# State-space set-up before the q, k, v projection, the projected tiles spread through the stage, and a fill moved under the merge

## What was changed

The set-up products and the `ws` transposes now stand ahead of the first projected tile. Tiles 0 and 1 follow the S products of the first direction, tiles 2 to 4 those of the second, tile 5 the y products, tile 6 the first turn of y and tile 7 the second. Other PSUM banks are used for y, `resp` goes to the space of `bb`, T0 is filled between the two directions, and the rotary groups are tiles 0 to 3, 4 to 5 and 6 to 7. ScalarE's stream is put in the same order. The 28 MB fill is issued when the attention is finished, at the start of the merge.

```diff
@@ -211,7 +211,7 @@
         xs = ws
         t0 = ssmT[:].rearrange("p c t -> p (c t)").rearrange("p (g m) -> p g m", g=GROUPS)
         wrot = rope[:].rearrange("p a i d -> p (a i d)").rearrange("p (r j b) -> p r j b", r=2, j=PAIRS)
-        resp = rope[:].rearrange("p a i d -> p (a i d)")[:, 0:2 * SSM].rearrange("p (d n) -> p d n", d=2)
+        resp = bb[:].rearrange("p r q c -> p r (q c)")
         stage = ublk[:].rearrange("p g s c -> p (g s c)").rearrange("p (t n) -> p t n", t=STEP)
 
         flat = vp[:].rearrange("p r q e c -> p (r q e c)")
@@ -589,9 +589,6 @@
                 f(ublk[:, :, k, :], psum[:, 2 + k % 2, 0:SSM].rearrange("p (g c) -> p g c", c=CH), ACT.Copy)\
                     .then_inc(S("u_taken"), 1)
 
-            act.dma_start(y_rows.rearrange("(b p) d -> p b d", p=P)[:, MAIN:MAXB, :], bcast(const[:, 0:D], 1, MAXB - MAIN))\
-                .then_inc(S("y_tail_set"), 16)
-
             for q in range(4):
                 act.wait_ge(S("Ut_ready"), q + 1)
                 f(Ug[:, 4 * q:4 * q + 4, :], psum[:, 4 + q % 2, :], ACT.Copy).then_inc(S("Ug_taken"), 1)
@@ -611,15 +608,16 @@
                 for h in range(HEADS + KV):
                     own.add(f(sqj[:, h], qk[:, i, HD * h:HD * h + HD], ACT.Square, accum_out=qkss[:, 0, i, h:h + 1]))
 
-            def root_qk(half):
-
-                ts = slice(NT // 2 * half, NT // 2 * half + NT // 2)
-                own.wait()
-                f(qkss[:, 1, ts], qkss[:, 0, ts], ACT.Sqrt, scale=1.0 / HD, bias=EPS).then_inc(S("qkroot"), 1)
-
-            act.wait_ge(S("tile_set"), 3)
-            for i in range(2):
+            def root_qk(lo, hi):
+
+                own.wait()
+                f(qkss[:, 1, lo:hi], qkss[:, 0, lo:hi], ACT.Sqrt, scale=1.0 / HD, bias=EPS).then_inc(S("qkroot"), 1)
+
+            def qkv(i):
+
                 take_qkv(i)
+                act.wait_ge(S("qkv_taken"), i + 1)
+                square_qk(i)
 
             act.wait_ge(S("resp_ready"), 1)
             f(resp, psum[:, 4:6, 0:SSM], ACT.Copy).then_inc(S("resp_taken"), 1)
@@ -627,33 +625,34 @@
                 d, r, q = k // 4, k // 2 % 2, k % 2
                 act.wait_ge(S("ws_ready"), k + 1)
                 f(ws[:, d, r, 4 * q:4 * q + 4, :], psum[:, 6 + k % 2, :], ACT.Copy).then_inc(S("ws_taken"), 1)
-            act.wait_ge(S("qkv_taken"), 2)
-            for i in range(2):
-                square_qk(i)
-            for i in range(2, NT):
-                take_qkv(i)
-                act.wait_ge(S("qkv_taken"), i + 1)
-                square_qk(i)
-                if i % 4 == 3:
-                    root_qk(i // 4)
+            act.wait_ge(S("tile_set"), 3)
+            for i in range(5):
+                qkv(i)
+                if i == 3:
+                    root_qk(0, 4)
 
             for q in range(4):
                 act.wait_ge(S("y_ready"), q + 1)
-                b = 2 * (q % 2)
+                b = 4 + 2 * (q % 2)
                 f(yg[:, 4 * q:4 * q + 4, :].rearrange("p (k h) b -> p h k b", h=2),
                   psum[:, b:b + 2, 0:2 * NBLK].rearrange("p h (k b) -> p h k b", k=2), ACT.Gelu_apprx_tanh)\
                     .then_inc(S("y_taken"), 1)
+            qkv(5)
+            root_qk(4, 6)
             for q in range(4):
                 act.wait_ge(S("yk_ready"), q + 1)
                 o = ytok.rearrange("p s (g c) -> p g s c", c=CH)[:, 4 * q:4 * q + 4]
-                i_ = psum[:, 2 + q % 2, :].rearrange("p (g s c) -> p g s c", g=4, s=STEP)
+                i_ = psum[:, 6 + q % 2, :].rearrange("p (g s c) -> p g s c", g=4, s=STEP)
                 f(o, i_, ACT.Copy).then_inc(S("yk_taken"), 1)
+            qkv(6)
             for k in range(4):
                 hh, q = k // 2, k % 2
                 act.wait_ge(S("yT_ready"), k + 1)
                 o = yT[:, hh, :].rearrange("p (b s) -> p s b", s=STEP)[:, 4 * q:4 * q + 4, :]
                 i_ = psum[:, 4 + k, :].rearrange("p (s b) -> p s b", s=4)
                 f(o, i_, ACT.Copy).then_inc(S("yT_taken"), 1)
+            qkv(7)
+            root_qk(6, 8)
             act.wait_ge(S("qk_ready"), NT)
             for i in range(NT):
                 tok = slice(P * i, P * i + P)
@@ -690,6 +689,8 @@
 
 
             act.wait_ge(S("O_taken"), 2 * HEADS)
+            act.dma_start(y_rows.rearrange("(b p) d -> p b d", p=P)[:, MAIN:MAXB, :], bcast(const[:, 0:D], 1, MAXB - MAIN))\
+                .then_inc(S("y_tail_set"), 16)
 
             def weights_hi(f_):
                 act.wait_ge(S(f"ld_m{f_ % 2}"), 16 * (f_ // 2 + 1))
@@ -1028,15 +1029,18 @@
                      [t4[k][:, 0:DP * n].rearrange("p (q n) -> p q n", n=n) for k in range(2)])
                 n *= 2
 
-            dve.wait_ge(S("ld_ssm"), 48)
-            dve.wait_ge(S("T0_ready"), 16 * (2 * STEP - 1))
-            for g in range(GROUPS):
-                own.add(v.scalar_tensor_tensor(out=t0[:, g, :].rearrange("p (t c) -> p t c", t=STEP),
-                                               in0=ident.rearrange("p (t c) -> p t c", t=STEP),
-                                               scalar=dskip[:, g:g + 1], in1=stage[:, :, CH * g:CH * g + CH],
-                                               op0=ALU.mult, op1=ALU.add))
-            own.wait()
-            v.engine_nop().then_inc(S("T0_taken"), 1)
+            def fill_t0():
+
+                dve.wait_ge(S("ld_ssm"), 48)
+                dve.wait_ge(S("T0_ready"), 16 * (2 * STEP - 1))
+                for g in range(GROUPS):
+                    own.add(v.scalar_tensor_tensor(out=t0[:, g, :].rearrange("p (t c) -> p t c", t=STEP),
+                                                   in0=ident.rearrange("p (t c) -> p t c", t=STEP),
+                                                   scalar=dskip[:, g:g + 1], in1=stage[:, :, CH * g:CH * g + CH],
+                                                   op0=ALU.mult, op1=ALU.add))
+                own.wait()
+                v.engine_nop().then_inc(S("T0_taken"), 1)
+
             for d in range(DIRS):
 
                 dve.wait_ge(S("S_ready"), d + 1)
@@ -1074,6 +1078,8 @@
                 tt(xim, xim, tb[:, :, keep], ALU.add)
                 own.wait()
                 v.engine_nop().then_inc(S("X_ready"), 1)
+                if d == 0:
+                    fill_t0()
 
             def heads(ap):
                 return ap.rearrange("p (h d) -> p h d", d=HD)
@@ -1096,15 +1102,14 @@
                 if m == 0:
                     tsc(rope[:, 0], rope[:, 0], scale, ALU.mult)
                     tsc(rope[:, 1], rope[:, 1], scale, ALU.mult)
-            for half in range(2):
-                ts = slice(NT // 2 * half, NT // 2 * half + NT // 2)
-                if half:
-                    dve.wait_ge(S("qk_ready"), NT // 2)
-                dve.wait_ge(S("qkroot"), half + 1)
-                own.add(v.reciprocal(qkss[:, 2, ts], qkss[:, 1, ts]))
-                own.wait()
-
-                for i in range(NT // 2 * half, NT // 2 * half + NT // 2):
+            for group, (lo, hi) in enumerate(((0, 4), (4, 6), (6, 8))):
+                if group:
+                    dve.wait_ge(S("qk_ready"), lo)
+                dve.wait_ge(S("qkroot"), group + 1)
+                own.add(v.reciprocal(qkss[:, 2, lo:hi], qkss[:, 1, lo:hi]))
+                own.wait()
+
+                for i in range(lo, hi):
                     if i >= 1:
                         dve.wait_ge(S("qk_ready"), i)
                     for m, (at, n) in enumerate(((0, HEADS), (QW, KV))):
@@ -1649,10 +1654,6 @@
                         ins = mm(psum[:, bank, 0:n], xnT[:, c, P * i:P * i + P], wqkv[:, c, at:at + n],
                                  start=(c == 0), stop=(c == NC - 1))
                 ins.then_inc(S("qkv_ready"), 1)
-            pe.wait_ge(S("ld_wqkv"), 16)
-            project(0)
-            project(1)
-
             pe.wait_ge(S("vp_ready"), 1)
             pe.wait_ge(S("Ug_taken"), 4)
             for j in range(PAIRS):
@@ -1678,6 +1679,7 @@
 
             pe.wait_ge(S("resp_taken"), 1)
             pe.wait_ge(S("ws_taken"), 8)
+            pe.wait_ge(S("ld_wqkv"), 16)
             for d in range(DIRS):
                 if d:
                     pe.wait_ge(S("S_taken"), d)
@@ -1688,10 +1690,9 @@
                             ins = mm(psum[ST * gg:ST * gg + ST, 4 + 2 * r + j // 4, P * (j % 4):P * (j % 4) + P],
                                      ws[:, d, r, j, ST * gg:ST * gg + ST], u_, start=True, stop=True)
                 ins.then_inc(S("S_ready"), 1)
-                for i in range(2 + 3 * d, 5 + 3 * d):
+                for i in ((0, 1), (2, 3, 4))[d]:
                     project(i)
 
-            pe.wait_ge(S("qkv_taken"), NT)
             pe.wait_ge(S("X_ready"), DIRS)
             pe.wait_ge(S("T0_taken"), 1)
             for q in range(4):
@@ -1699,7 +1700,7 @@
                     pe.wait_ge(S("y_taken"), q - 1)
                 for half in range(2):
                     j = 2 * q + half
```

(8 more changed lines are left out.)

## The program it belongs to

```python
xn = rmsnorm(h, g_mix[i])
proj = xn @ w_in[i]
q, k, v, u, gate_a, gate_s = jnp.split(proj, IN_SPLITS, axis=-1)      # 512, 128, 128, 256, 1024, 1024
q = axial_rope(rmsnorm(q.reshape(B, L, N_HEADS, HEAD_DIM), q_norm[i]), row_ang, col_ang)
k = axial_rope(rmsnorm(k.reshape(B, L, N_KV_HEADS, HEAD_DIM), k_norm[i]), row_ang, col_ang)
attn = block_attention(q, k, v)
ssm = s5_branch(u, a_re[i], a_im[i], log_dt[i], b_re[i], b_im[i], c_re[i], c_im[i],
                d_skip[i], w_glu[i], b_glu[i])
merged = (jax.nn.sigmoid(gate_a) * (attn @ w_attn_up[i])
          + jax.nn.sigmoid(gate_s) * (ssm @ w_ssm_up[i]))
h = h + merged @ w_out[i]
h = h + moe(...)                                    # 64 experts of width 128, top 8, one shared
...
def s5_branch(...):                                 # 16 groups of 16 channels, 64 complex states each
    ...
    for d in range(N_DIR):                          # one scan forward, one backward
        ...
    y = jax.nn.gelu(y.reshape(B, L, SSM_WIDTH))
    y = y * jax.nn.sigmoid(y @ w_glu.astype(f32) + b_glu.astype(f32))
```

## Baseline

| what | value |
|---|---|
| median of 3 runs | 1674.32 us (1673.51 to 1677.72) |
| the profiled execution's own time | 1685.19 us |
| its span | 1683.5 us, mean granted clock 0.959 |
| TensorE matmuls busy | 1548.5 us (92%) |
| VectorE busy | 791.1 us (47%) |
| ScalarE busy | 442.5 us (26%) |
| chain that ended last | PE 70%, DVE 14%, DMA 9% |
| fill of `y_rows` | 28672 KB, 78.1 us to landing |

### Its profile

One profiled execution on the slowest core, in us unless ns is written; L12 is line 12 of the kernel. 1 busy time (PEld: TensorE's weight loads), 2 busy tenths in 40 slices (PEclk: granted clock), 3 DMA queues, 4 the chain that ended last, 5 costly groups with the idle time before them and its releaser, 6 DMA issues.

```text
span 1683.5 us, 19966 instructions
## 1 busy us (share of the span) xinstructions
PE 1548.5 (92%) x7698; PEld 1047.4 (62%) x7698; DVE 791.1 (47%) x1312; ACT 442.5 (26%) x897; POOL 239.2 (14%) x337
## 2 busy tenths in 40 slices
PE   6999779999899999979988789999999999973997
PEld 5776554544467667668844356676677677643765
DVE  6649856667541211143277722322322322336895
ACT  4133443333331110132201012222222222222443
POOL 1000000000000000000000032222322232227540
PEclk9989889999999999999989899999999999996999
DMA  6593000000030010033260489999999999859881
GB/s 248 201 398 126 1 1 1 1 1 35 1 119 35 35 69 35 0 135 128 101 275 0 149 335 401 386 381 373 344 371 378 343 371 364 305 222 327 290 294 51
DMA packets 72031, 321.09 MB, mean 191 GB/s; under 512 B 12608, under 2 KB 14976, under 8 KB 61312
## 3 DMA queue, kind: packets, MB, share of 16 engines
q1 hardware_dynamic: 31344, 180.32, 28.3%
q0 software_dynamic: 33408, 110.13, 17.3%
q10 hardware_dynamic: 7184, 29.36, 4.4%
HBM read 241.09 MB, written 89.13 MB: 196 GB/s over the span
## 4 chain that ended last, share of the span: by engine, by line
PE 70%; DVE 14%; DMA 9%; issue 3%; SPq 2%; POOL 1%; ACT 1%; POOLq 0%; DVEq 0%; ACTq 0%
PE psum L1974 12%; PE psum L1992 7%; PE psum L1787 7%; DMA y_rows<-lp 6%; PE psum L1834 5%; PE psum L1850 3%; PE psum L1848 3%; PE psum L1849 3%; PE psum L1961 3%; PE psum L1810 2%; PE psum L1630 2%; PE psum L1811 2%; PE psum L1911 2%; PE psum L1873 2%; PE psum L2043 2%
## 5 line engine op out<-in xcount | busy, mean ns | idle before, releaser
L1974 PE MATMUL psum<-wexp,xgT 128*32 128x256 f32 (+1 forms) x2176 | 296.5, 386 | 6.9 <-DMA wexp<-in_w_exp 6.9
L1974 PEld LDWEIGHTS psum<-wexp,xgT 128*32 128x32 f32 (+1 forms) x2176 | 229.7, 149 | 85.5 <-issue 38.8
L568 ACT ACTIVATE lp<-psum 128x512 f32<-128x512 f32 (+1 forms) x164 | 70.1, 437 | 374.0 <-PE psum L1974 187.2
L1992 PE MATMUL psum<-wexp,lp 128*32 128x512 f32 (+1 forms) x544 | 156.8, 609 | 0.0
L1787 PE MATMUL psum<-pexp,vaug 128*128 128x512 f32 x256 | 132.7, 599 | 0.0
L876 DVE TENSOR_TENSOR sg<-sg,psum 128x512 f32<-128x512 f32 x32 | 20.6, 684 | 202.3 <-ACT sg L568 202.3
L1510 DVE COPY lp<-psum 128x512 f32<-128x512 f32 x82 | 56.5, 689 | 121.9 <-DMA y_rows<-lp 101.6
L568 ACT ACTIVATE pexp<-psum 128x512 f32<-128x512 f32 x128 | 76.4, 597 | 139.7 <-PE psum L1811 139.7
L1848 PE MATMUL psum<-xh,wh 128*128 128x512 f32 x256 | 106.0, 414 | 0.0
L1504 DVE COPY lp<-psum 128x128 f32<-128x128 f32 x82 | 24.0, 292 | 168.9 <-PE psum L1980 168.9
L1161 DVE TENSOR_REDUCE smax<-psum 128x1 f32<-128x1024 f32 x64 | 78.1, 1222 | 47.9 <-PE psum L1773 47.9
(11 more groups left out here) (295 smaller groups left out, 2553.1 us busy)
## 6 DMA issues: line engine op xcount, KB each, us to landing
wexp<-in_w_exp SPq DMA_DIRECT2D x72, 1536.0 KB, 9.8
y_rows<-lp POOLq DMA_DIRECT2D x82, 512.0 KB, 10.6
y_rows<-const ACTq DMA_DIRECT2D x1, 28672.0 KB, 78.1
wm<-in_w_merge SPq DMA_DIRECT2D x8, 1408.0 KB, 5.9
htile<-in_x SPq DMA_DIRECT2D x8, 512.0 KB, 3.7
h_rows<-htile SPq DMA_DIRECT2D x8, 512.0 KB, 2.6
hn_rows<-hntile SPq DMA_DIRECT2D x8, 512.0 KB, 2.6
wpg<-in_w_ple_gate SPq DMA_DIRECT2D x16, 256.0 KB, 11.7
```

Source lines behind the costliest of these rows:

```text
L568: return nc.scalar.activation(out_, in_, func, **kw)
L1974: ins = mm(psum[own_rows, 2 + b, 0:2 * F], xgT[:, b, c, own_rows], wexp[:, slot, 2 * F * c:2 * F * c + 2 * F], start=(c == 0), stop=(c == ...
L1992: ins = mm(psum[own_rows, 4 + 2 * b + nh, :], hidT[:, b, own_rows], wexp[:, slot, at:at + HALF], start=True, stop=True)
```

## A guess before measuring

The prediction took TensorE's stream, with three tiles behind the scans, to bound the stage: last tile ready near 216 us, 11 us later, attention equally later, the fill counted as nothing. Likeliest was 1685 us, range 1678 to 1691.

## Timing with the edit

Change in run time: +0.86%.

| | median us | runs | ratio to before |
|---|---|---|---|
| before | 1675.62 (1673.51 to 1678.29) | 5 | |
| changed | 1689.49 (1684.40 to 1694.07) | 5 | 1.0086, 95% interval 1.0064 to 1.0107 |

The changed kernel is 0.86% slower, 13.9 us by the medians.

The account below looks back on a forecast made before the run.

Parts of the forecast that it names:

- VectorE starts about 20 us sooner and ends the scans near 150.: VectorE, freed of two tiles of 10.4 us each ahead of the set-up, starts near 85 us, ends scans near 150.
- Three tiles behind the scans make TensorE the bound.: TensorE's stream behind the scans: y to 164 us, tile 5 174.5, tile 6 192, second turn 194, tile 7 near 204.5.
- The first turn of y stops on two PSUM banks, which ScalarE drains only after its work on tile 5.: TensorE's first turn waits for ScalarE's tile 5 copy, squares, root (3.9 us) and table load (1.3), ending near 182 us.
- Behind tile 7, the last, come 3.9 us to the root and 0.4 + 2 x 3.6 us on VectorE.: After tile 7, root and two VectorE rotations make the last tile ready near 216 us, 11 us later than before.
- The 28 MB fill of `y_rows` counts for nothing in either place.: The fill's 78 us transfer under the merge, whose weights are needed some 40 us after issue, removes and adds no time.
- The forecast's way to about 1672 us: Strongest opposite case: full-clock set-up, shorter waits, last tile at 195 us, stage end 207, cheaper start; no separate chance given.

## Looking back

### Why the prediction was right in direction and size, and where its sum was short

**The main cause.** Three of the eight projected q, k, v tiles were put behind VectorE's scans, with y and its two turns between them. That made TensorE's stream, and behind it the last tile's squares, root and rotation, the bound of a stage that VectorE had set. The last tile's projection ended at 212.4 us instead of 175.5, and k could be started at 223.9 instead of 204.9. With these three tiles and ScalarE's work on them put back ahead of y, and everything else of the change kept, the kernel took 1672.63 us against 1673.12 for the kernel before (ratio 0.9988, 0.9969 to 1.0006), where the change measured 1.0086 (1.0064 to 1.0107).

TensorE does the same work in both orders, so the cost isn't more work. In the traces of the two, 24.3 us apart at the start of k, the change's TensorE stream ends 15.2 us later (212.4 against 197.2). It waits 3.44 us for the scans and 4.95 us for PSUM banks, runs at half clock behind both waits, took 16.1 us for the set-up products where the other took 14.5, and reached this stage 2.6 us later in that execution. The remaining 9.1 us stand behind it: 11.5 us of ScalarE and VectorE work on the last tile, which the other order does beside y, in place of 2.4 us until the copies of the turned y were done. This split is read from one execution of each; only the whole is shown by the times.

**The forecast.** It said slower, 1685 us, in a range of 1678 to 1691. Measured were 1689.49 us beside 1675.62 for before: inside the range, and 13.9 us of loss where 11 were forecast. The time came nearer than the stage did, and that is luck: the last rotated tile was forecast near 216 us and came at 223.9, 19.1 us later than before instead of 11. Some of that lateness did not arrive in the time. At the attention's first matmul it was 17.7 us and at the merge's 15.4, with a higher granted clock at the start and at the end of the attention stage (0.87 and 0.89 against 0.77 and 0.77), which the forecast did not have.

**VectorE starts about 20 us sooner and ends the scans near 150.** Direction right, size short: it started 15.9 us sooner, at 89.4, and ended at 154.2. The main term that was too small is the set-up products of the state-space branch, taken to last as long as before, 12.9 us. They took 16.1. Two smaller terms of 0.8 us each: TensorE now waits for ScalarE's copies of u ahead of them (0.78 us), which the first tile hid before, and the execution reached this point later (transposes at 63.7 against 62.9). Before, the first five of the eight groups of these products ran at or near full clock (1.2 to 1.4 us each) and three at half (2.2 us). After, the first did, and a part of the second. The granted clocks of the kernel before (columns: stretch, its length, busy us of PE, PEld, DVE, ACT and POOL, PEclk, DMA share, GB/s):

```profile
86.00:92.00 6.00, 6.00 (x61) 5.59 (x59) 0.00 (x0) 1.10 (x4) 0.00 (x0) 0.99 1.02 412
92.00:98.50 6.50, 6.50 (x37) 6.12 (x37) 0.00 (x0) 0.00 (x0) 0.00 (x0) 0.50 1.02 406
```

And of the changed kernel, these products and then y, the first turn and tile 6:

```profile
67.00:83.00 16.00, 16.00 (x96) 15.06 (x97) 4.20 (x4) 0.00 (x0) 0.00 (x0) 0.56 0.00 1
154.00:158.00 4.00, 3.73 (x24) 3.28 (x24) 3.89 (x10) 1.79 (x6) 0.00 (x0) 0.57 0.00 0
181.00:186.00 5.00, 0.15 (x2) 0.00 (x0) 0.39 (x2) 4.94 (x27) 0.00 (x0) 0.91 0.00 0
186.00:188.00 2.00, 1.89 (x9) 1.92 (x10) 1.97 (x7) 1.05 (x2) 0.00 (x0) 0.50 0.00 0
188.00:192.00 4.00, 4.00 (x6) 1.53 (x5) 3.90 (x9) 0.60 (x1) 0.00 (x0) 0.51 0.01 4
192.00:200.00 8.00, 8.00 (x28) 4.98 (x27) 1.00 (x2) 0.00 (x0) 0.00 (x0) 1.00 0.00 0
```

Most of the stretch from 67 to 83 us was at 1.2 GHz (mean 0.56), though the profile has TensorE busy all through. Ahead of these products stood two tiles of 512-column matmuls before, and after only 128-column transposes with waits of 0.2 to 0.8 us. Whether that is what brought the clock down sooner was not tried by itself.

**Three tiles behind the scans make TensorE the bound.** Right, and shown by putting them back. The ends forecast and measured: the sixth tile (tile 5) at 174.5 and 180.3; first turn of y at 182 and 188.0; tile 6 at 192 and 200.3; tile 7 at 204.5 and 212.4. The gaps are the 4.2 us of the later scans, 1.5 us on y (15.5 instead of 14, its start at a mean clock of 0.57 after a wait of 3.4 us), and 2.0 us on tile 6.

**The first turn of y stops on two PSUM banks, which ScalarE drains only after its work on tile 5.** Right: 4.95 us of wait, released by ScalarE's copy behind tile 5's squares, a table load of 1.28 us and the root. What was left out is what the wait does next: the four rows from 181 to 200 show 5 us with almost no work, then a clock of 0.50 for the following 6 us, then 1.00. Tile 6 took 12.5 us for 10.5. With ScalarE draining the turn ahead of tile 5's squares the wait was 0.90 us, tile 6 took 10.49 us at full clock, the last rotation ended 6.8 us sooner, and the median was 1685.88 us for 1689.49. The Trainium skill, "TensorE: Matmul & The Clock Gate", Part 1, "What's actually happening", has the clock halved after idleness and given back by activity. These rows agree for the wait, but the set-up products show a halved clock (mean 0.56) also where the profile calls the engine busy.

**Behind tile 7, the last, come 3.9 us to the root and 0.4 + 2 x 3.6 us on VectorE.** Right: 3.9 us from the last projection (212.4) to the end of the root (216.3), and 7.4 from the reciprocal (216.44) to the last rotation's end (223.89).

**The 28 MB fill of `y_rows` counts for nothing in either place.** Right as far as the times tell. The kernel before with the fill alone moved under the merge gave a ratio of 1.0005 (0.9986 to 1.0024), so at most 4 us; the changed kernel with the fill issued early again took 1688.53 us, ratio 1.0078 (1.0050 to 1.0107). It was counted at 78 us of transfer under the merge and took 89.4 there. The forecast's way to about 1672 us (the set-up at full clock, shorter waits, a cheaper start without the early fill) had the stage end at 207 us, still 2 us later than before. So it asked for some 4 us from the fill, and the fill moved alone gave at most 2 (lower end of its ratio). The Trainium skill, "DMA: Bandwidth & Descriptors", section "Issuing engines are not separate DMA queues", says that transfers of different issuing engines interleave on the same DMA engines. The traces agree: small transfers issued by another engine landed after 7.8 us beside the fill and 2.2 us without it.

**The rest.** The lateness in the two traces (17.7 us at the attention's first matmul, 15.4 at the merge's) is within what the times allow (10.7 to 17.9 us from the ratio's interval). The set-up itself began at 64.3 to 67.0 us in the profiled executions of kernels whose code up to there is the same or nearly so, and single spans scattered by up to 8 us behind the merge's start with the same code there. What makes one execution differ from the next was not looked into.

### What to carry to other kernels

Work that is moved off the front of a stage goes somewhere: add up the stream of the engine that carries it to its new end, and not only the start of the engine that is freed. Here the work was free while it ran beside a VectorE chain that was longer than TensorE's; three of its pieces put behind that chain's result cost 13.9 us, though VectorE had started 15.9 us sooner. Where one engine's instruction stream serves two consumers, put the short copies that release PSUM banks ahead of long work that nobody waits for yet.

### What was not expected of the hardware

- TensorE's granted clock was mostly at half (mean 0.56 over 16 us, 1.0 being 2.4 GHz) during products of 32 columns with back-to-back records, so a busy share of 100% does not mean a full clock. The same products took 12.9 us (13.1 in the kernel with the fill alone moved) behind two projected tiles, and 14.5 and 16.1 to 16.3 us behind transposes in four executions.
- A wait of 4.95 us was followed by about 6 us at half clock, so it cost TensorE about 7 us in all; one of 0.90 us was followed by none.
- The 28 MB fill took 89.4 us to land under the merge and 78.1 us in its early place, and the merge was as long in both (from its first to its last matmul on one line 246.6 us both times).
- Beside the fill the small transfers not only landed later (7.8 us for 2.2); SyncE's queue also took 1.5 us to issue each instead of 0.6.
